# RWKV edges of a two-layer encoder trunk: the inverse's last sums and transposition ahead of the output norm and the decay sums, level copies first, key products in step 0, constant products removed

## The chip, the cores and the metric

One core of a Trainium2 chip runs the whole kernel. The metric is the device time in microseconds (us) of one execution.

## The reference, cut to what matters

The trunk has two layers over 512 positions and 1024 channels, in fp32. Each layer has a token mixer and a gated MLP with a width-3 convolution. The mixer joins latent attention (4 heads) with a bidirectional RWKV-7 group (8 heads of 64). The change touches only the second:

```
def step(state, inp):
    r_t, w_t, k_t, v_t, kk_t, a_t = inp
    sa = einsum('bhvk,bhk->bhv', state, -kk_t)
    state = state * w_t + sa[..., None] * (kk_t * a_t) + v_t[..., None] * k_t
    y = einsum('bhvk,bhk->bhv', state, r_t)
# run over the sequence forwards and backwards, y_f + y_b, then a norm per head,
# plus bonus = sum(r * k_bonus * r_k) * v, times a gate
```

## The kernel before, in words

The scan is computed in chunks of 64 positions, so a sequence is 8 chunks. Two heads and both directions are done together as one block, which gives four blocks per layer (`RB = 4`). `rwkv_round(l, cur, nxt)` runs the chunk scan of block `cur` in 8 steps `s`, and in its gaps the preparation of block `nxt = cur + 1` (`new`), the beginning of the block after that (`new + 1`, "early", while there is one) and the end of the one before (`old`, "tail"). What follows the eighth step, until the first solve of the next round, is called an edge here. Edge 0 follows round 0 (`cur == 0`), and so on; edges 0 and 1 have early work, edge 2 has none, and round 3 builds nothing. Round 0 has no tail; the attention's output norm is put in it.

Each engine has its own program of the round, in the order of its function (`rwkv_round` and `level_rest` or `edge` in the blocks of PE, ACT and DVE). Semaphores with named stages (`own(sem, instruction, "name")` and `wait_ge(sem, sem.at("name", it))`) tie them together. An engine runs its queue strictly in order, so whatever stands behind a waiting instruction waits too.

One step, by the lines of the kernel before:

- PE `scan_state` (L666 to L674) multiplies by the state; ACT `scan_state` (L1201) copies R; PE `scan_solve` (L685) multiplies by the chunk's inverse; ACT `scan_solve` (L1208) copies SA; PE `scan_update` (L695, L703) adds to state and output; DVE `scan_state` (L1783) scales the new state, called S0 to S6.
- Besides, PE `scan_gram` (L628) and DVE `scan_ring` (L1777) make a masked product G of two steps ahead; PE `scan_tokens` (L641 to L644) and ACT `scan_ring` (L1196) turn the tokens, K and T; PE `scan_values` is L651.

The chunk's inverse (a triangular 64 x 64 one for each chunk, head and direction) of the next block is made in these parts:

- PE `rwkv_triangle` (L544) makes the triangles of direction 0 in the edge and of direction 1 in step 0 of the next round, ACT `triangle` (L1137) copies them.
- DVE `inverse_in` (L1687) and `inverse_half` (L1693) bring them in, `inverse_8` (L1699 to L1707), `inverse_16_*` (L1680, L1714 to L1729) and `inverse_32_*` (L1680, L1742, L1756, L1758) double the size of what is inverted, and `inverse_out` (L1766), the stage "out", transposes the result. ACT `inverse_rows` (L1146) and `inverse_second` (L1152, L1154) copy between halves in between.
- In the edge, PE `level_turn` (L568), `level_low` (L577) and `level_join` (L589) make the last level from 32-wide blocks, with ACT's copies of the same names behind each (L1167, L1173, L1180: X, T and Z), and DVE and ACT `diagonal` (L1772, L1159). The next round's first solve needs Z.

The early work for block `new + 1` is: PE `rwkv_early` (L530) with ACT's `early_decay` (L1096) and `early_rate` (L1108, tanh); ACT `early_shift` (L1102); DVE `decay_sum` (L1624); ACT `grown` and `shrunk` (L1113, L1118, exponentials of those sums); ACT `factor` (L1123); DVE `queries` and `removals` (L1631 to L1646, the last of a direction is its stage b), `keys` (L1651, L1653) and `bonus` (L1657, L1659). The tail of the block before is PE L711, L716, L721, ACT L1221 to L1236 (a logarithm and an exponential) and DVE `tail_norm` (L1790 to L1794). The attention's output norm is PE `out_norm_sums` (L608) and ACT `out_norm_log` (L1308), at edge 0.

`keep_clock` (L561) issues three products of constants, of which nothing is used, on PE once the stage "join" is reached, in edges 1 and 2. ACT loads a table when the next function is not in the one that it holds: the logarithm and the exponential or tanh need different ones in this program.

## Time and profile before

| what | value |
|---|---|
| median of 3 runs | 1720.39 us (1717.49 to 1728.47) |
| the profiled execution | 1716.83 us, span 1714.9 us |
| busy share of the span, PE / DVE / ACT / POOL | 92% / 59% / 43% / 17% |
| chain that ended last | PE 55%, issue 29%, DVE 6%, ACT 5%, POOL 4% |
| rounds of layer 0, by S0 of round 0 to the last S of round 3 | 265.83 to 430.68 us |
| the same of layer 1 | 1095.59 to 1263.34 us |

A timeline row gives the start, the length, the engine, the line, the operation with what it writes and reads, the number of instructions, and in brackets the idle time of the engine just before it and what ended it. The granted clock in a windows row is a share of the full 2.4 GHz, so 0.50 is 1.2 GHz. The profiled execution is 3.6 us shorter than the median.

### The profile page before, as it was taken

What the parts mean: (1) busy time and instruction counts of PE and PEld (TensorE: products, weight loads), DVE (VectorE), ACT (ScalarE), POOL (GpSimd) and SP (SyncE); (2) the same over time, 40 slices, a digit from 0 to 9 for tenths busy, and PEclk for the clock granted to TensorE, in tenths of its full rate; (3) what the DMA queues carried; (4) which work ended last, traced back from release to release, by engine and by line L of the source; (5) the groups of instructions that cost most, each with busy time, mean ns of one, the idle gap of its engine ahead of it and who ended that gap; (6) DMA issues with size and microseconds to landing.
All of it is one profiled execution on the core that took longest, in us unless ns stands there. A gap on an engine that the chain in (4) does not pass through costs nothing.

```text
span 1714.9 us, 29188 instructions
## 1 busy us (share of the span) xinstructions
PE 1584.3 (92%) x11824; PEld 1174.2 (68%) x11824; DVE 1012.5 (59%) x1525; ACT 744.5 (43%) x1217; POOL 291.7 (17%) x124
## 2 busy tenths in 40 slices
PE   2899998988989999999989999998898999999997
PEld 0667446666768888888857754565666888888885
DVE  6686887785257677754344366788732644444333
ACT  3454656666343332322234554576563333333222
POOL 1233000001222212212304300000012222211220
PEclk8899999898999999999989999988999999999999
DMA  8355011000326555543204200100013222222221
GB/s 319 111 211 203 16 50 39 3 2 2 124 77 224 179 183 193 196 172 141 81 24 144 78 25 1 39 2 2 2 47 127 98 83 89 98 98 98 98 73 49
DMA packets 34657, 163.06 MB, mean 95 GB/s; under 512 B 3840, under 2 KB 4096, under 8 KB 25856
## 3 DMA queue, kind: packets, MB, share of 16 engines
q1 hardware_dynamic: 34560, 161.65, 26.7%
q8 instruction: 75, 1.23, 0.3%
q14 instruction: 22, 0.18, 0.0%
HBM read 159.54 MB, written 2.10 MB: 94 GB/s over the span
## 4 chain that ended last, share of the span: by engine, by line
PE 55%; issue 29%; DVE 6%; ACT 5%; POOL 4%; DMA 1%; POOLq 0%; DVEq 0%; ACTq 0%; SPq 0%
PE bank L514 8%; PE bank L516 8%; PE bank L515 8%; PE bank_pair L514 3%; PE bank_pair L516 3%; PE bank_pair L515 3%; POOL work_parts L2171 2%; PE bank_pair L628 2%; POOL proj_weights_parts L2166 2%; PE bank L685 1%; PE bank L874 1%; PE bank L651 1%; PE bank L666 1%; PE bank L695 1%; PE bank L907 1%
## 5 line engine op out<-in xcount | busy, mean ns | idle before, releaser
L514 PE MATMUL bank<-work_parts,y_mix_parts 128*128 128x512 f32 x792 | 314.5, 397 | 10.3 <-DVE work_parts L1887 10.3
L516 PE MATMUL bank<-work_parts 128*128 128x512 f32 x792 | 315.0, 398 | 0.0
L2166 POOL TENSOR_TENSOR proj_weights_parts<-proj_weights,proj_weights_hi_parts 128x1024 fp32r<-128x1024 f32 x54 | 131.7, 2444 | 802.1 <-ACT proj_weights_hi_parts L1049 717.3
L2171 POOL TENSOR_TENSOR work_parts<-work,y_mix_parts 128x1024 fp32r<-128x1024 f32 x66 | 159.9, 2422 | 585.0 <-ACT y_mix_parts L1053 585.0
L1900 DVE TENSOR_TENSOR work_parts<-work,y_mix_parts 128x1024 fp32r<-128x1024 f32 x66 | 165.2, 2503 | 77.1 <-ACT y_mix_parts L1053 77.1
L515 PE MATMUL bank<-work_parts,y_mix_parts 128*128 128x512 f32 x528 | 209.0, 396 | 0.0
L514 PEld LDWEIGHTS bank<-work_parts,y_mix_parts 128*128 128x128 f32 x792 | 150.0, 189 | 45.9 <-issue 11.9
L1053 ACT ACTIVATE y_mix_parts<-work 128x1024 fp32r<-128x1024 f32 x132 | 132.8, 1053 | 110.5 <-PE bank L516 51.5
L516 PEld LDWEIGHTS bank<-work_parts 128*128 128x128 f32 x792 | 149.7, 189 | 35.7
L514 PE MATMUL bank<-work_parts,proj_weights_hi_parts 128*128 128x512 f32 x272 | 112.6, 414 | 26.8 <-DVE work_parts L1887 24.4
L515 PEld LDWEIGHTS bank<-work_parts,y_mix_parts 128*128 128x128 f32 x528 | 100.4, 190 | 24.4
L516 PE MATMUL bank<-work_parts,proj_weights_parts 128*128 128x512 f32 x272 | 109.1, 401 | 0.0
L516 PE MATMUL bank_pair<-work_parts 128*128 128x512 f32 x264 | 104.5, 396 | 0.0
L514 PE MATMUL bank_pair<-work_parts,y_mix_parts 128*128 128x512 f32 x264 | 104.1, 394 | 0.0
L515 PE MATMUL bank<-mixer_inputs_parts,y_mix_parts 128*128 (+1 forms) x264 | 103.8, 393 | 0.0
L1504 ACT ACTIVATE work<-bank,params 128x512 f32<-128x512 f32 x44 | 34.3, 780 | 155.8 <-PE bank L516 155.8
L1551 DVE CUSTOM_DVE_ANT_0 work<-work,c_act 128x1024 f32<-128x1024 f32 x64 | 77.9, 1255 | 14.3 <-DMA work<-ada_dram 14.2
L515 PE MATMUL bank<-work_parts,proj_weights_hi_parts 128*128 128x512 f32 x208 | 84.0, 404 | 0.0
L1490 ACT ACTIVATE work_parts<-mixer_inputs 128x512 fp32r (+1 forms) x44 | 25.3, 623 | 133.3 <-PE bank_pair L516 133.3
L514 PEld LDWEIGHTS bank<-work_parts,proj_weights_hi_parts 128*128 128x128 f32 x272 | 52.5, 193 | 44.5 <-issue 29.0
L2093 DVE TENSOR_TENSOR mixer_inputs_parts<-mixer_inputs,work_parts 128x512 f32 (+1 forms) x44 | 28.4, 688 | 89.6 <-ACT work_parts L1490 89.6
L2100 DVE SCALAR_TENSOR_TENSOR work<-bank,params,work 128x511 f32<-128x511 f32 x44 | 33.0, 749 | 80.6 <-ACT work L1504 80.6
(300 smaller groups left out, 3066.2 us busy)
## 6 DMA issues: line engine op xcount, KB each, us to landing
work<-mlp_dram SPq DMA_DIRECT2D x66, 1024.0 KB, 5.2
work<-ada_dram SPq DMA_DIRECT2D x64, 512.0 KB, 4.3
proj_weights<-tiles_dram SPq DMA_DIRECT2D x57, 512.0 KB, 3.6
x_res<-ada_dram SPq DMA_DIRECT2D x24, 512.0 KB, 4.9
x_res<-x_dram SPq DMA_DIRECT2D x2, 2048.0 KB, 10.6
mixer_inputs<-ada_dram SPq DMA_DIRECT2D x8, 512.0 KB, 17.5
work<-mlaw_dram SPq DMA_DIRECT2D x4, 640.0 KB, 4.3
out_dram<-x_res SPq DMA_DIRECT2D x8, 256.0 KB, 2.2
```

The source lines that it names most:

```text
L514: mm(out, w_hi, x_hi, start=start, stop=False)
L515: mm(out, w_hi, x_lo, start=False, stop=False)
L516: return mm(out, w_lo, x_hi, start=False, stop=stop)
L628: last = mm(PS[3 + e][half, d * P:(d + 1) * P], BK[p][d][rows, s, h, :], ZR[p][d][rows, s, :, :].rearrange("p a t -> p (a t)"), start=True ...
L1053: F(MW_H[q][:, half], MW_IN[q][:, half], ACT.Identity).then_inc(msp_a.sem, msp_a.one(f"h{half}"))
L1504: F(CV[q], PS[2 * q][:, :], ACT.Identity, bias=col(PR, i * 2 + (PRM["conv_b"] + q)), scale=col(PR, i * 2 + (PRM["conv_w"] + NF + q))).then ...
L1551: dve.tensor_tensor_reduce(out=slots[u], in0=slots[u], in1=CACT, scale=0.5, scalar=0.0, op0=ALU.mult, op1=ALU.add, accum_out=dots[:, u:u + ...
L1900: TTT(MW_L[q][:, 1], MW_IN[q][:, 1], plain(MW_H[q][:, 1]), ALU.subtract).then_inc(msp_v.sem, msp_v.one("l1"))
L2093: TTT(rest, block, plain(ACT_H[q][:, j, :]), ALU.subtract).then_inc(act_v.sem, act_v.one(f"l{j}"))
L2100: STT(CV[q][:, 1:SEQ], PS[2 * q][:, 0:SEQ - 1], col(PR, i * 2 + (PRM["conv_w"] + 2 * first + q)), CV[q][:, 1:SEQ], ALU.mult, ALU.add).then ...
L2166: pool.tensor_tensor(ring_l[s], ring[s], plain(ring_h[s]), ALU.subtract).then_inc(spl_q.sem, spl_q.one(f"t{s}"))
L2171: pool.tensor_tensor(MW_L[q][:, 0], MW_IN[q][:, 0], plain(MW_H[q][:, 0]), ALU.subtract).then_inc(msp_q.sem, msp_q.one("l0"))
```

## The change

- DVE: `inverse_in` and `inverse_half` go from step 0 to step 1, and the later parts of the inverse are dealt out anew: `inverse_8` in steps 2 and 3, all of the first two `inverse_16` parts in step 3, `inverse_16_end` in step 4. `keys` and `bonus` are issued in step 0 of the next round in all rounds, not only in round 0. In step 7 the last sums and `inverse_out` come first, then `tail_norm` and `decay_sum`. In the edge both diagonal copies and the mask of G1 come before `queries` and `removals`.
- ACT: `inverse_rows` goes from step 1 to 2, `inverse_second` from 4 to 5, `factor` from the edge to step 0 of the next round. In the edge the output norm's logarithm, the tokens' copy and the X copies come before the early rates, and the exponentials come after the T copies.
- PE: the constant products and the wait for "x161" go; the early rate products come after the tokens (and, in edge 0, after the wait for the output norm's logarithm); the triangle of `new + 1`, direction 0, comes last in the edge, behind `level_join` and the tokens.

All names' computations are the same. How the edge after round 1 stands in each engine's queue is shown here as the programs have it; a name in these rows is the program's memory for all of a kind, so the line tells the function.

PE, edge 1 up to the first solve of round 2, before (L561 constants, L568 level turn, L628 gram 1, L651 values, L577 level low, L544 triangle, L589 level join, L641 to L644 tokens, L685 solve):

```order
L561 MATMUL bank<-constants 128x512 x3
L568 MATMUL bank<-constants,work 32x32 x32
L628 MATMUL bank_pair<-work 64x128 x8
L651 MATMUL bank<-work 64x64 x4
L577 MATMUL bank<-work 32x32 x32
L544 MATMUL bank<-work 32x64 x32
L589 MATMUL bank<-work 32x32 x32
L641 MATMUL bank<-constants,work 128x128 x2
L643 MATMUL bank<-constants,mixer_inputs 128x128
L644 MATMUL bank<-constants,work 128x128
L685 MATMUL bank<-rstd,work 64x64 x4
```

And now (L530 early rates, L561 level turn, L621 gram 1, L644 values, L570 level low, L582 level join, L634 to L637 tokens, L544 triangle, L678 solve):

```order
L530 MATMUL bank<-mixer_inputs 128x512 x2
L561 MATMUL bank<-constants,work 32x32 x32
L621 MATMUL bank_pair<-work 64x128 x8
L644 MATMUL bank<-work 64x64 x4
L570 MATMUL bank<-work 32x32 x32
L582 MATMUL bank<-work 32x32 x32
L634 MATMUL bank<-constants,work 128x128 x2
L636 MATMUL bank<-constants,mixer_inputs 128x128
L637 MATMUL bank<-constants,work 128x128
L544 MATMUL bank<-work 32x64 x32
L678 MATMUL bank<-rstd,work 64x64 x4
```

The constants are gone, the early rates stand right ahead of the level turn (before, they stood ahead of the tokens), and the triangle has moved from between level low and level join to the last place before the solve.

DVE, from the n16 products of round 1 on, before (L1790 to L1794 tail norm, L1624 decay sums, L1756 last sums, L1766 "out", L1777 mask G0, then the queries):

```order
L1680 TENSOR_TENSOR work<-work 128x1024
L1790 SCALAR_TENSOR_TENSOR squares<-mixer_inputs,params,squares 128x512
L1792 SCALAR_TENSOR_TENSOR squares<-squares,params,y_mix 128x512
L1794 TENSOR_TENSOR y_mix<-squares,bank 128x512
L1624 SCALAR_TENSOR_TENSOR work<-constants,work 128x512 x2
L1756 TENSOR_REDUCE lane_inverse<-work 128x8x8 x2
L1758 COPY lane_inverse<-lane_inverse 64x8x16
L1766 STREAM_TRANSPOSE work<-lane_inverse 64x32x32
L1777 TENSOR_TENSOR work<-bank_pair,constants 128x512
L1631 TENSOR_TENSOR work<-mixer_inputs,proj_weights_hi 128x8x63
```

And now (L1743 last sums, L1753 "out", L1777 to L1781 tail norm, L1611 decay sums, L1764 masks G0 and G1, L1759 diagonals, then the queries):

```order
L1667 TENSOR_TENSOR work<-work 128x1024
L1743 TENSOR_REDUCE lane_inverse<-work 128x8x8 x2
L1745 COPY lane_inverse<-lane_inverse 64x8x16
L1753 STREAM_TRANSPOSE work<-lane_inverse 64x32x32
L1777 SCALAR_TENSOR_TENSOR squares<-mixer_inputs,params,squares 128x512
L1779 SCALAR_TENSOR_TENSOR squares<-squares,params,y_mix 128x512
L1781 TENSOR_TENSOR y_mix<-squares,bank 128x512
L1611 SCALAR_TENSOR_TENSOR work<-constants,work 128x512 x2
L1764 TENSOR_TENSOR work<-bank_pair,constants 128x512
L1759 COPY work<-work 32x16x32 x2
L1764 TENSOR_TENSOR work<-bank_pair,constants 128x512
L1618 TENSOR_TENSOR work<-mixer_inputs,proj_weights_hi 128x8x63
```

Last sums and "out" have moved ahead of the tail norm and the decay sums, and the mask G0 stays behind all of them.

ACT, edge 0, now (L1195 the output's copy, L1295 logarithm, L1176 tokens, L1157 X copies, L1098 early rates, L1149 diagonals, L1163 T copies, L1103 and L1108 exponentials):

```order
L1195 ACTIVATE squares<-bank 128x512
L1295 ACT_TABLE_LOAD
L1295 ACTIVATE mixer_inputs<-bank,constants 128x512
L1176 ACTIVATE work<-bank 128x512
L1157 ACTIVATE work<-bank 32x512 x2
L1098 ACT_TABLE_LOAD
L1098 ACTIVATE work<-bank,derived 128x512 x2
L1149 ACTIVATE work<-work 32x16x32 x2
L1163 ACTIVATE work<-bank 32x512 x2
L1103 ACTIVATE proj_weights_hi<-work 128x512
L1108 ACTIVATE work<-work 128x512
L1103 ACTIVATE proj_weights_hi<-work 128x512
```

The rows from L1098 on stood ahead of the logarithm before (the exponentials first), without the second table load.

The diff:

```diff
@@ -553,13 +553,6 @@
                     pe.wait_ge(tl_a.sem, tl_a.at("cp", it - 2))
                 own(bon_p, mm(PS[5][:, :], head_ones, KDD[0], start=True, stop=True), "BON")
-            def keep_clock(it, stage, count):
-
-
-                pe.wait_ge(inv_v.sem, inv_v.at(stage, it))
-                for _ in range(count):
-                    mm(PS[1][:, :], ident, scan_mask, start=True, stop=True)
-
             def level_turn(it):
                 pe.wait_ge(inv_v.sem, inv_v.at("out", it))
@@ -596,10 +589,10 @@
                 scan_gram(it, 1)
                 scan_values(it, 0)
                 level_low(it)
+                level_join(it)
+                scan_tokens(it, b, 1)
                 if early:
                     rwkv_triangle(it + 1, 0)
-                level_join(it)
-                scan_tokens(it, b, 1)
             def out_norm_sums(l):
@@ -763,18 +756,15 @@
                 own(sc_p, last, "Y")
                 if build:
                     scan_gram(new, 0)
-                    if early:
-                        rwkv_early(new + 1, nxt + 1, 1)
                     pe.wait_ge(sc_a.sem, sc_a.at(f"SA{NCH - 1}", it))
                     if cur == 0:
                         out_norm_sums(l)
-                    pe.wait_ge(inv_v.sem, inv_v.at("x161", new))
                     scan_tokens(new, nxt, 0)
                     pe.wait_ge(tl_a.sem, tl_a.at("y", it))
                     if cur == 0:
                         pe.wait_ge(on_a.sem, on_a.at("ln", l))
-                    else:
-                        keep_clock(new, "join", 3)
+                    if early:
+                        rwkv_early(new + 1, nxt + 1, 1)
                     level_turn(new)
                     level_rest(new, nxt, early)
@@ -1180,16 +1170,6 @@
                     own(lev_a, F(XT[it % 2][rows, :, :, 32:64], PS[LEVEL_BANK(it) + e][rows, :].rearrange("p (d c t) -> p d c t", d=2, c=NCH),
                                  ACT.Identity), f"Z{e}")
-            def level_rest(it, early):
-
-                for q in range(2):
-                    diagonal(it, q)
-                level_low(it)
-                scan_state(it, 0)
-                if early:
-                    triangle(it + 1, 0)
-                level_join(it)
-
             def scan_ring(it, s):
                 act.wait_ge(sc_p.sem, sc_p.at(f"K{s}", it))
@@ -1248,8 +1228,10 @@
                     if s == 0:
                         scan_ring(it, 1)
                     if build and cur and s == 0:
+                        for d in D2:
+                            factor(new, nxt, d)
                         triangle(new, 1)
-                    if build and s == 1:
+                    if build and s == 2:
                         inverse_rows(new)
                     if trail and s == 1:
                         tail_square(old)
@@ -1261,7 +1243,7 @@
                         out_norm_scale(l)
                     if trail and s == 3:
                         tail_log(old)
-                    if build and s == 4:
+                    if build and s == 5:
                         inverse_second(new)
                     if early and s == 5:
                         early_decay(new + 1, nxt + 1)
@@ -1269,9 +1251,6 @@
                         tail_scale(old)
                     if early and s == 6:
                         early_shift(new + 1)
-                    if early and s == 7:
-                        grown(new + 1, 0)
-                        shrunk(new + 1, 0)
                     if not build and s in (0, 2):
                         split_tile(l, NPROJ + s // 2)
                     if not build and s in (1, 3, 5):
@@ -1282,18 +1261,26 @@
                         y_head(l, s - 1)
                         y_head(l, s)
                 tail_take(it)
-                if early:
-                    grown(new + 1, 1)
-                    shrunk(new + 1, 1)
-                    early_rate(new + 1, nxt + 1)
-                    if cur == 0:
-                        out_norm_log(l)
-                    for d in D2:
-                        factor(new + 1, nxt + 1, d)
+                if cur == 0:
+                    out_norm_log(l)
                 if build:
                     scan_ring(new, 0)
                     level_turn(new)
-                    level_rest(new, early)
+                if early:
+                    early_rate(new + 1, nxt + 1)
+                if build:
+                    for q in range(2):
+                        diagonal(new, q)
+                    level_low(new)
+                if early:
+                    for d in D2:
+                        grown(new + 1, d)
+                        shrunk(new + 1, d)
+                if build:
+                    scan_state(new, 0)
+                    level_join(new)
+                if early:
+                    triangle(new + 1, 0)
             def out_norm_square(l, i):
@@ -1809,36 +1796,35 @@
                         scan_ring(it, s + 2)
                     if build:
                         if s == 0:
-                            if cur == 0:
-                                for d in D2:
-                                    keys(new, nxt, d)
-                                bonus(new, nxt)
+                            for d in D2:
+                                keys(new, nxt, d)
+                            bonus(new, nxt)
+                        if s == 1:
                             for half in range(2):
                                 inverse_in(new, half)
                             inverse_half(new)
-                        if s == 1:
-                            inverse_8(new, 1, 5)
                         if s == 2:
-                            inverse_8(new, 5, 8)
+                            inverse_8(new, 1, 7)
+                        if s == 3:
+                            inverse_8(new, 7, 8)
                             inverse_16_first(new)
-                        if s == 3:
                             inverse_16_second(new)
-                            inverse_16_end(new)
                         if s == 4:
                             bonus_end(new, nxt)
+                            inverse_16_end(new)
                             inverse_32_first(new)
                         if s == 5:
                             inverse_32_mid(new)
                         if s == 6:
                             inverse_32_second(new)
                         if s == 7:
+                            inverse_32_end(new)
+                            inverse_out(new)
                             if trail:
                                 tail_norm(old, cur - 1)
                             if early:
                                 for d in D2:
                                     decay_sum(new + 1, d)
-                            inverse_32_end(new)
-                            inverse_out(new)
                     else:
                         if s == 0:
                             out_norm_rows(l)
@@ -1859,19 +1845,13 @@
             def edge(l, nxt, early):
                 new = l * RB + nxt
-                if early:
-                    queries(new + 1, nxt + 1, 0)
-                    removals(new + 1, nxt + 1, 0)
                 for q in range(2):
                     diagonal(new, q)
-                if early:
-                    queries(new + 1, nxt + 1, 1)
-                    removals(new + 1, nxt + 1, 1)
                 scan_ring(new, 1)
                 if early:
                     for d in D2:
-                        keys(new + 1, nxt + 1, d)
-                    bonus(new + 1, nxt + 1)
+                        queries(new + 1, nxt + 1, d)
+                        removals(new + 1, nxt + 1, d)
             def out_norm_rows(l):
```

## Rows read from the trace of the kernel before

**Rows 1.** Timeline, DVE, round 0, layer 0: start us, us, engine, line, operation [idle before]
```profile
270.01 0.75 DVE L1659 SCALAR_TENSOR_TENSOR work<-work,derived,mixer_inputs 128x512 f32<-128x512 f32 x1
...
272.97 0.29 DVE L1783 TENSOR_TENSOR rstd<-bank,chunk_ends 128x128 f32<-128x128 f32 x1
...
284.20 0.29 DVE L1783 TENSOR_TENSOR rstd<-bank,chunk_ends 128x128 f32<-128x128 f32 x1 [0.73 <-PE bank L695]
```

**Rows 2.** Timeline, PE, round 0: first products after S1
```profile
273.32 0.45 PE L666 MATMUL bank<-rstd,work 64*64 64x64 f32 x8 [3.10 <-DVE rstd L1783]
```

**Rows 3.** Windows, DVE, round 1 and edge 1 (start:end, us, busy, count, clock)
```profile
328.75:329.96 1.21, 1.13 (x3) 1.00 0.00 0
341.79:343.97 2.18, 2.11 (x5) 1.00 0.00 0
343.97:346.22 2.25, 2.25 (x4) 1.00 0.00 0
346.22:348.51 2.29, 2.00 (x4) 1.00 0.00 0
351.07:353.73 2.66, 2.63 (x8) 0.75 0.00 0
```

**Rows 4.** Windows, ACT: inverse's second part; one direction's two exponentials
```profile
330.45:332.18 1.73, 1.68 (x3) 1.00 0.04 9
345.22:346.38 1.16, 1.15 (x2) 1.00 0.00 0
```

**Rows 5.** Timeline, ACT, round 1, step 5
```profile
335.47 1.28 ACT L1096 ACT_TABLE_LOAD   x1
336.76 1.27 ACT L1096 ACTIVATE work<-bank,derived 128x512 f32<-128x512 f32 x2
337.92 0.28 ACT L1201 ACTIVATE rstd<-bank 128x128 f32<-128x128 f32 x1
```

**Rows 6.** Timeline, DVE, round 2, steps 4 and 5
```profile
379.52 0.29 DVE L1783 TENSOR_TENSOR rstd<-bank,chunk_ends 128x128 f32<-128x128 f32 x1 [1.03 <-PE bank L695]
...
380.92 2.28 DVE L1680 TENSOR_TENSOR work<-work 128x2048 f32<-128x2048 f32 x1
383.12 0.29 DVE L1783 TENSOR_TENSOR rstd<-bank,chunk_ends 128x128 f32<-128x128 f32 x1
```

**Rows 7.** Timeline, PE, edge 1
```profile
348.11 0.41 PE L641 MATMUL bank<-constants,work 128*128 128x128 f32 x2 [2.81 <-issue]
...
348.57 4.44 PE L561 MATMUL bank<-constants 128*128 128x512 f32 x6
...
357.44 1.20 PE L589 MATMUL bank<-work 32*32 32x32 f32 x64 [0.21 <-ACT work L1173]
...
360.01 0.35 PE L685 MATMUL bank<-rstd,work 64*64 64x64 f32 x5 [0.79 <-ACT work L1180]
```

**Rows 8.** Timeline, DVE: out in edges 1 and 2, and S0 after edge 1
```profile
348.51 2.08 DVE L1766 STREAM_TRANSPOSE work<-lane_inverse 64x1024 f32<-64x1024 f32 x1 [0.26 <-DVE lane_inverse L1758]
...
361.94 0.28 DVE L1783 TENSOR_TENSOR rstd<-bank,chunk_ends 128x128 f32<-128x128 f32 x1
...
392.54 2.06 DVE L1766 STREAM_TRANSPOSE work<-lane_inverse 64x1024 f32<-64x1024 f32 x1 [0.26 <-DVE lane_inverse L1758]
```

**Rows 9.** Timeline, ACT: T copies in edges 0 and 1
```profile
306.37 1.21 ACT L1173 ACTIVATE work<-bank 32x512 f32<-32x512 f32 x2 [0.62 <-PE bank L577]
...
356.18 1.21 ACT L1173 ACTIVATE work<-bank 32x512 f32<-32x512 f32 x2 [0.20 <-PE bank L577]
```

**Rows 10.** Timeline, PE: level join and first solve of edge 0, first solve of edge 2
```profile
308.13 1.92 PE L589 MATMUL bank<-work 32*32 32x32 f32 x64
...
311.42 0.59 PE L685 MATMUL bank<-rstd,work 64*64 64x64 f32 x6 [0.33 <-ACT work L1180]
...
404.75 0.55 PE L685 MATMUL bank<-rstd,work 64*64 64x64 f32 x5 [0.33 <-ACT work L1180]
```

**Rows 11.** Windows of one microsecond, PE, edge 0
```profile
308.00:309.00 1.00, 1.00 (x40) 0.50 0.00 0
```


## The prediction

> **What bounds the kernel now.** I read the page first, then one-microsecond and longer windows for the clock, then the timelines of TensorE (PE), VectorE (DVE) and ScalarE (ACT) through both layers' four RWKV rounds. The change touches nothing else (no DMA, nothing on SyncE or GpSimd), so some 360 of the 1714.9 us are at stake. A round of eight steps is a chain: state products (PE), copy R (ACT), solve (PE), copy SA (ACT), update (PE), decay S (DVE, L1783). An edge is the passage from one round to the next: the last part of the triangular inverse on DVE, its transposition ("out", L1766), the level products on PE with their copies on ACT, the first solve. What to look for in each place is who is late. In round 0, DVE: the decay S1 starts at 272.97, right after the key products and the inverse's input transposes; PE idled 3.10 us for it [rows 1, 2]. In round 1's step 5, ACT: a table load and the early decay run until 338.0, and R6 follows with no idle time [rows 5]. In round 2's step 4, DVE: its big product ends when S5 starts [rows 6]. In an edge, first "out", then PE, which is still busy with the constant products when "out" is ready, then the copies [rows 7 to 9]. I write a + for time lost; layer 1 repeats the pattern within tenths unless I say so.
>
> **Round 0: −3.3 us per layer.** The inverse's input (transposes and copy) moves from step 0 to step 1, so S1 can start when the bonus products end: 270.76 instead of 272.97, −2.2 [rows 1]. DVE then has some 3.2 us in step 1, 3.3 in step 2, 3.75 in step 3, against 11.23 for these three steps before (S1 to S4 [rows 1]); 10.2 is −1.0 more, also because PE's long idle time goes, after which its clock had fallen. Bounds −2.2 to −3.3; I take −3.3, since each step's DVE work is from its own rows.
>
> **Rounds 0 and 1: +3.3 per layer.** The three ACT copies of the inverse's second part (1.73 [rows 4]) move from step 4 to step 5, in front of the table load and the early decay. In step 4 ACT had idle time behind them; in step 5 it has none before R6 [rows 5]. R6 is on the chain, and steps 6 and 7 wait for it link by link, so nothing gives it back: +1.7 in round 1, +1.6 in round 0. Bounds 0 (if PE were late by as much) and +3.4.
>
> **Table loads: +0.8 in round 1, the rest in the edge.** The output norm's logarithm now comes before the early rates (tanh), so edge 0 loads a table between them, and round 1's tail must load the logarithm's again: 1.28 each [rows 5], in the second less the 0.4 of the copy that leaves step 1 there. In round 2 that copy's leaving gives 0.4 back. For the four added loads, 5.1 us by the row, the Trainium skill (ScalarE: Activation LUTs, What ACT_TABLE_LOAD costs) has about 1.28 us for the load itself, with which the row agrees, and a drain of 1.38 more; by that rule the sum would be 5.5 larger. The trace has the first activation 0.01 us behind the load [rows 5], so the row's price stands.
>
> **Round 2: +0.9 per layer.** Step 4 on DVE gets the end of the 16-wide inverse (1.21 [rows 3]) beside the mask, the bonus and the 2.28 us product. S4 to S5 was 3.60, without idle time [rows 6]; it becomes 4.9: +1.3, less the 0.4 above. In rounds 0 and 1 this step lasts 5.0 anyway, as PE waits there for the bonus to issue the early decay's products, and hides it. Bounds −0.4 and +0.9.
>
> **Edge 0: +2.5 per layer.** The output norm's sums and logarithm hold the level transposes as before, so the earlier "out" gives nothing here. On ACT, table load 1.28, early rates 1.26 and the two diagonal copies 1.28 now come between the transposes' copies (done 304.0) and the T copies: these start at 307.8 instead of 306.37 [rows 9], +1.4. Behind them stand four exponentials (2 × 1.16 [rows 4]) before R0 and the Z copies. The next block's triangle, which PE now issues after the tokens and ahead of the first solve, waits for b0: first exponential 0.6 after the T copies' end (309.0), then 2.66 of DVE [rows 3], 312.3; triangle 1.1 to 1.9; solve at 313.4 to 314.2 instead of 311.42 [rows 10]. ACT then copies that triangle (1.1) ahead of SA0: +0.4. Bounds +1.4 (the triangle hidden) and +3.2.
>
> **Edge 1: +0.3 per layer.** Here the change does what it is shaped for. With the n16 products done at 341.8, last sums and join 2.29 [rows 3] and "out" 2.08 [rows 8] end at 346.2, not 350.6. PE is free then, for the constant products, which held it until 353.0 (348.57 + 4.44 [rows 7]), are gone: the level transposes start 6.8 earlier. But the next thing in PE's queue, gram 1, waits for DVE's mask G0, and in front of that now stand tail norm 2.18 and decay sums 2.25 [rows 3]: 350.6, mask done 351.2. Level-low ends 353.4, its copies (1.2 [rows 9]) 354.7 instead of 357.4: only 2.7 of 6.8 is left. Then exponential 0.6 and 2.66 of DVE give b0 at 358.0, triangle to 359.1, solve 359.2 instead of 360.01 [rows 7]; the triangle's copies eat most of that, S0 at 361.2 instead of 361.94 [rows 8]: −0.7 with PE at 2.4 GHz. At 1.2 GHz the 32-wide level products take 1.92 instead of 1.20 [rows 7, 10], and low, join and triangle add up to 1.9: +1.2. Before, layer 1 paid part of it already. Value between: +0.3.
>
> **Edge 2: −2.6 per layer.** No early work stands here. "Out" ends 392.4 instead of 394.6 [rows 8] and no constant products follow. G0 waits only for the tail norm: mask done 395.2, level-low ends 397.4 to 398.1, copies 1.2, join 1.2 to 1.9, Z copies 1.2, solve 401.4 to 402.8 instead of 404.75 [rows 10]: −2.0 to −3.3.
>
> **Clock in the steps after an edge: +0.4 per layer.** Edge 0's granted clock was 0.50 (1.2 GHz) around the level products [rows 11], after several short idle times. In edge 1 PE was idle for 2.81 and fell during the constant products [rows 7]; those ran at half speed, and it was back at full speed for the level products of layer 0. In the new order PE idles 3.9 us between the transposes and gram 1, so the fall comes later, onto real work; a step 0 at half clock costs about 1 us. Bounds 0 and 1.5. The Trainium skill (TensorE: Matmul & The Clock Gate, What's actually happening) says that the throttled state is the default and activity releases it, which speaks against dropping the constant products; taken alone it would give the half-clock rival below, and edge 0, busy but with small tiles, agrees.
>
> **Sum.** Per layer −3.3 + 3.3 + 0.8 + 2.5 + 0.3 + 0.9 − 2.6 + 0.4 = +2.3, so +4.6 for two. On the profiled execution (1716.8 for a span of 1714.9) that is 1721.4; on the median, 3.6 above it, 1725.0. A new median may lie anywhere between, and I take 1723. The low ends of all terms add to −11, the high ends to +15.
>
> **Rivals.**
> 1. The edges pay in full (faster). If G0 did not gate, edge 1 would gain the 6.8 of the earlier transposes and edge 2 about 4.5; with round 0's 3.3 and the ACT copies hidden, 2 × 14.6 = 29, from the 1718.4 under my 1723: 1689. For it: PE does stand still there. Against: the queue order on DVE is fixed, and G0 stands behind 4.4 us of work. Chance 0.04.
> 2. Moved copies and triangle are hidden. R6 is not late and the first solve does not wait for b0: 3.3 + 1.7 less per layer, −10: about 1713. For it: slack of tenths on PE in step 5. Against: ACT has no idle time before R6 [rows 5]. Chance 0.22.
> 3. Half clock in the edges. Terms of edges 1 and 2 at their upper bounds and 1.5 in the steps after: +2.6 per layer: about 1728. For it: edge 0 [rows 11]. Chance 0.22.
> 4. The clock stays down far into each round (slower by more than 1%). In PE's timeline a full-speed step lasts 3.1 us, the one after round 0's idle time 4.4. If the fall starts with the idle time before gram 1 and lasts four steps in each of the six edges, that is 6 × 4 × 1.3 = 31, less the 8 that edges pay now, on 1723: 1746. It decides from three such steps on. Against: steps keep PE busy, and after edge 0 it was back within step 0. Chance 0.04.
> My forecast has the remaining 0.48.
>
> **Numbers.** 1% is 17 us, about what a measurement of this kernel can tell from no change. Forecast and rivals 2 and 3 lie within it, nearly whole. The range 1710 to 1734 holds them and leaves out rivals 1 and 4. Faster by over 1%: 0.05; within: 0.90; slower by over 1%: 0.05.
>
> **What would show it.** In the profile after: S1 of round 0 starts with no idle time behind the bonus products; R6 of rounds 0 and 1 with no idle time behind the early decay, step 5 to 6 about 1.7 longer; in edge 1 "out" some 2.2 after the n16 products, then an idle PE until the mask G0; a triangle's wait for b0 ahead of the first solve; two table loads more per layer; from one round's S6 to the next's 5.2 more over edge 0 and round 1, 1.4 more over edge 1 and round 2, 2.6 less over edge 2 and round 3. I am wrong if the first solve comes right behind the tokens, if R6 has idle time before it, or if the granted clock is 1.00 through an edge, or 0.50 for several steps.

## The result, and the profile after

| | median us | executions |
|---|---|---|
| before, on the same chip | 1717.62 (1712.55 to 1728.47) | 20 |
| after | 1731.82 (1724.44 to 1739.18) | 20 |

The ratio is 1.0083, 95% interval 1.0069 to 1.0098: 14.2 us slower, 8.8 above the forecast of 1723.0, inside the range and within 1%. The profiled executions have spans of 1714.9 and 1732.3 us, 17.4 apart, so the stages below show 3 us more than the medians do.

First the size by stage. The starts of DVE's decay S (S0 to S6 of a round, L1783 before, L1770 after), read from the timeline, cut each layer into rounds (S0 to S6) and edges (S6 to the next S0). In brackets is the time at half clock, added up from windows of one microsecond on PE. All are us of the profiled executions, layer 0 / layer 1.

| | before | after | after minus before | expected |
|---|---|---|---|---|
| round 0 | 26.6 (3) / 26.7 (3) | 25.2 (0) / 25.1 (0) | -1.4 / -1.5 | -1.7 |
| edge 0 and round 1 | 47.4 (10) / 47.3 (10) | 53.6 (13) / 53.9 (14) | +6.2 / +6.6 | +5.2 |
| edge 1 and round 2 | 46.3 (3) / 48.9 (10) | 50.2 (17) / 50.4 (17) | +4.0 / +1.5 | +1.4 |
| edge 2 and round 3 | 44.6 (10) / 45.0 (10) | 45.7 (17) / 45.8 (17) | +1.1 / +0.8 | -2.6 |
| sum | 164.9 (27) / 167.8 (34) | 174.7 (48) / 175.2 (48) | +9.9 / +7.4 | +2.3 |

Round 0 came out as priced. The other lines are above their price, and in each of them the time at half clock grew. The last line hides two parts in layer 0: edge 2 is 1.5 shorter, and round 3 behind it 2.6 longer, with 6 us at half clock where before had none. One window over layer 0's rounds shows the clock as a whole. Before and after (start:end, us, busy, count, granted clock):

```profile
265.00:440.00 175.00, 152.78 (x2930) 0.92 0.03 10
```
```profile
265.00:440.00 175.00, 145.59 (x2846) 0.86 0.03 10
```

VectorE of after, timeline (start us, us, engine, line, operation [idle before]); round 0, then edge 1:

```profile
270.72 0.28 DVE L1770 TENSOR_TENSOR rstd<-bank,chunk_ends 128x128 f32<-128x128 f32 x1
...
291.06 0.29 DVE L1770 TENSOR_TENSOR rstd<-bank,chunk_ends 128x128 f32<-128x128 f32 x1 [1.83 <-PE bank L688]
...
348.92 2.04 DVE L1753 STREAM_TRANSPOSE work<-lane_inverse 64x1024 f32<-64x1024 f32 x1 [0.26 <-DVE lane_inverse L1745]
...
352.39 0.69 DVE L1781 TENSOR_TENSOR y_mix<-squares,bank 128x512 f32<-128x512 f32 x1
352.99 2.33 DVE L1611 TENSOR_TENSOR_SCAN work<-constants,work 128x512 f32<-128x512 f32 x2
355.24 0.67 DVE L1764 TENSOR_TENSOR work<-bank_pair,constants 128x512 f32<-128x512 f32 x1
```

S1 of round 0 follows the bonus products with no idle time, 2.2 us earlier than in [rows 1]. S6, though, was kept waiting by PE. "Out" of edge 1 now ends near 351, ahead of the tail norm, and the mask G0 (355.24) stands behind it all. Counted from the round's S6 (344.66), "out" ends after 6.3 us and the mask after 11.3, both within 0.1 of the prediction's working.

ScalarE of after, timeline; round 0 step 5, edge 0 (303.86 to 307.75), round 1 step 5:

```profile
286.57 1.29 ACT L1144 ACTIVATE work<-lane_inverse 64x256 f32<-64x256 f32 x2
287.89 1.26 ACT L1086 ACTIVATE work<-bank,derived 128x512 f32<-128x512 f32 x2
289.05 0.28 ACT L1181 ACTIVATE rstd<-bank 128x128 f32<-128x128 f32 x1
...
303.86 1.28 ACT L1098 ACT_TABLE_LOAD   x1
305.16 1.26 ACT L1098 ACTIVATE work<-bank,derived 128x512 f32<-128x512 f32 x2
306.45 1.28 ACT L1149 ACTIVATE work<-work 32x512 f32<-32x512 f32 x2
307.75 1.20 ACT L1163 ACTIVATE work<-bank 32x512 f32<-32x512 f32 x2
...
340.27 1.28 ACT L1086 ACT_TABLE_LOAD   x1
341.57 1.26 ACT L1086 ACTIVATE work<-bank,derived 128x512 f32<-128x512 f32 x2
342.72 0.28 ACT L1181 ACTIVATE rstd<-bank 128x128 f32<-128x128 f32 x1
```

In both rounds R6 (L1181) stands right behind the early decay, with the inverse's second part (L1144, in round 1 alike) ahead of it: the link of [rows 5], 1.7 longer. In edge 0 the load, the early rates and the diagonals stand between the X copies and the T copies, which start 16.7 behind S6; before it was 13.9 ([rows 9], 306.37). (Of the rows that the section on the change lists from L1098 on, only the early rates and the exponentials stood ahead of the logarithm before; the diagonals and the T copies stood behind it.)

TensorE of before, timeline, edge 0 (the output norm's sums, the level transposes):

```profile
297.14 3.70 PE L608 MATMUL bank<-mixer_inputs,constants 128*128 128x512 f32 x8
...
301.71 1.09 PE L568 MATMUL bank<-constants,work 32*32 32x32 f32 x32 [0.43 <-ACT mixer_inputs L1308]
```

TensorE of after, timeline; end of round 0, edge 0 (to 314.31), edge 1:

```profile
289.38 0.45 PE L678 MATMUL bank<-rstd,work 64*64 64x64 f32 x8 [1.63 <-ACT rstd L1181]
...
295.56 4.66 PE L601 MATMUL bank<-mixer_inputs,constants 128*128 128x512 f32 x8
...
302.11 1.10 PE L561 MATMUL bank<-constants,work 32*32 32x32 f32 x32
...
309.00 1.92 PE L582 MATMUL bank<-work 32*32 32x32 f32 x64 [3.68 <-ACT work L1163]
...
312.45 1.93 PE L544 MATMUL bank<-work 64*32 64x64 f32 x64 [0.49 <-DVE work L1633]
314.31 0.50 PE L678 MATMUL bank<-rstd,work 64*64 64x64 f32 x5
...
353.22 2.04 PE L530 MATMUL bank<-mixer_inputs 64*128 64x512 f32 x2 [2.70 <-DVE y_mix L1781]
355.20 1.88 PE L561 MATMUL bank<-constants,work 32*32 32x32 f32 x32
357.01 1.13 PE L621 MATMUL bank_pair<-work 64*64 64x128 f32 x16
...
358.69 1.92 PE L570 MATMUL bank<-work 32*32 32x32 f32 x64
...
361.90 1.92 PE L582 MATMUL bank<-work 32*32 32x32 f32 x64 [1.29 <-ACT work L1163]
...
365.35 1.93 PE L544 MATMUL bank<-work 64*32 64x64 f32 x64 [0.49 <-DVE work L1633]
367.21 0.58 PE L678 MATMUL bank<-rstd,work 64*64 64x64 f32 x5
```

The triangle's wait for b0 (the last of direction 0's `removals`, L1633) ahead of the first solve is there in both edges. What the prediction does not have is the row at 353.22. The early rates' second product waits for the tail norm's last product on DVE, the stage "gt", because both use the same bank (`rwkv_early` waits for "gt" where `d == 1`), and the level transposes stand behind it in the queue. They start at 355.2, 4.2 after "out". The join, 1.20 in [rows 7], takes 1.92.

The clock, in windows on PE:

```profile
289.00:290.00 1.00, 0.49 (x10) 1.00 0.00 0
...
291.00:292.00 1.00, 1.00 (x22) 0.50 0.00 0
...
352.00:353.00 1.00, 0.00 (x0) 0.57 0.00 0
...
369.00:370.00 1.00, 1.00 (x40) 0.89 0.06 16
```

It falls right behind the new idle time of 1.63 at the end of round 0, and again in PE's idle time at 352, from where it stays at half until S0 of round 2.

### The profile page after: what moved, and what is told of

Read it like the earlier page. It is cut to its first block, busy times and chain, and to the rows that moved or that the text cites. A ratio compares the mean times of both kernels' runs of the same rounds, so it can differ in the third digit from the quotient of the medians.

```text
span 1732.3 us, 29140 instructions
## 1 busy us (share of the span) xinstructions
PE 1584.9 (91%) x11800; PEld 1177.4 (68%) x11800; DVE 1010.8 (58%) x1525; ACT 749.1 (43%) x1221; POOL 292.3 (17%) x124
## 3 DMA queue, kind: packets, MB, share of 16 engines
q1 hardware_dynamic: 34560, 161.65, 26.6%
## 4 chain that ended last, share of the span: by engine, by line
PE 52%; issue 29%; DVE 8%; ACT 6%; POOL 4%; DMA 1%; POOLq 0%; DVEq 0%; ACTq 0%; SPq 0%
PE bank L514 8%; PE bank L516 8%; PE bank L515 7%; PE bank_pair L514 3%; PE bank_pair L516 3%; PE bank_pair L515 3%; POOL work_parts L2151 2%; POOL proj_weights_parts L2146 2%; PE bank_pair L621 1%; PE bank L678 1%; PE bank L864 1%; PE bank L530 1%; PE bank L897 1%; PE bank L544 1%; PE bank L774 1%
## 5 line engine op out<-in xcount | busy, mean ns | idle before, releaser
L514 PEld LDWEIGHTS bank<-work_parts,y_mix_parts 128*128 128x128 f32 x792 | 149.9, 189 | 46.2 <-issue 11.9
```

The lines of the kernel that those rows point to most:

```text
L514: mm(out, w_hi, x_hi, start=start, stop=False)
```

## The experiments

Twelve kernels, each timed beside the kernel before, in 5 to 12 executions. The ratios are to before, with their 95% intervals; the change itself has 1.0083 in that measure. The edits shown are cut to the lines that carry them. The expectations set two theories against each other: "late links" (the moved ACT copies ahead of R6 and the new waits in the edges make the loss) and "clock" (TensorE's time at 1.2 GHz makes it).

**1. The rounds of after with the edges of before** (step 7 of DVE and the constant products count as edge; some lines stand for many).

```diff
+                    if cur:
+                        keep_clock(new, "join", 3)
                     level_turn(new)
...
-                            inverse_32_end(new)
-                            inverse_out(new)
                             if trail:
                                 tail_norm(old, cur - 1)
                             if early:
                                 for d in D2:
                                     decay_sum(new + 1, d)
+                            inverse_32_end(new)
+                            inverse_out(new)
```

> The changed kernel's rounds (key products in step 0, the inverse's parts dealt out anew) with the edges of before (last sums and out behind tail norm and decay sums, early rates and exponentials first, triangle before level join, constant products back). Both theories put most of the loss into the edges. Theory of the late links: against before, round 0 is some 1.5 us shorter, round 1 1.7 longer (no extra table loads here), round 2 1.2 longer, the edges slightly shorter as DVE no longer carries the key products there: 0 to +3 us against before, 11 to 14 below the changed kernel. Theory of the clock (the loss comes from PE at 1.2 GHz once the constant products are gone): also near before, with some 30 us of half clock in each layer instead of 48.

Measured: 1716.79 us, 0.9989 [0.9973, 1.0006]. With the edges of before the whole loss of 14 is gone, and beside those edges the rounds' changes neither cost nor gain in sum. This does not put the loss on the edges alone: experiment 4 wins 11 of it back by an edit in the rounds. Its two layers also hold the cleanest reading of the clock, shown in the last section.

**2. The constant products again, ahead of the early rates in edges 1 and 2.**

```diff
+                    if cur:
+                        keep_clock(new, "join", 3)
                     if early:
                         rwkv_early(new + 1, nxt + 1, 1)
```

> The changed kernel with the three constant products back in edges 1 and 2, but placed where PE idles now, between the tokens and the early rates. Theory of the late links: the critical waits (tail norm's last product, mask G0, b0) stay where they are; time within 2 us of the changed kernel, +12 to +16 against before. Theory of the clock: half clock falls from 48 us a layer to 35 or less and the time by 5 us or more, to +9 or less.

Measured: 1728.28, 1.0063 [1.0042, 1.0084], 3.5 less than after by the ratios. Its interval and after's overlap. In its trace 72 us of the two layers are at half clock instead of 96, and they take 7.8 less. So the removal seems to cost some 3.5 here, a quarter of the loss, but that is not clear of the noise, and the time lies outside what either theory had (+12 to +16, or +9 and less).

**3. The triangle of direction 0 in step 0, beside direction 1's.**

```diff
                     if s == 0 and build and cur:
+                        rwkv_triangle(new, 0)
                         rwkv_triangle(new, 1)
```

> The changed kernel with the triangle of direction 0 (PE product and ACT copies) moved from the end of the edge into step 0 of the next round, beside direction 1. Late links: in edges 0 and 1 the first solve no longer waits for b0 nor for the triangle, and SA0 not for its copies: 2.5 to 3.5 us less per edge, about 1 of it given back in step 0; four edges: 5 to 9 below the changed kernel, +5 to +9 against before. Clock: within 2 us of the changed kernel.

Measured: 1741.76, 1.0137 [1.0115, 1.0158]: 9 slower than after, and a miss of the expectation. TensorE and ScalarE of this kernel, timeline, step 0 of round 1:

```profile
321.76 1.93 PE L544 MATMUL bank<-work 64*32 64x64 f32 x64 [1.28 <-ACT work L1126]
```
```profile
320.54 1.07 ACT L1126 ACTIVATE work<-bank 64x512 f32<-64x512 f32 x2 [1.21 <-PE bank L544]
```

The second direction's products wait for ACT's copy of the first (`rwkv_triangle` waits for "B01" where `d == 1`). The step (S0 to S1) takes 10.2 instead of 5.6. Edges 0 and 1 got only 1.3 to 2.8 shorter by the triangle's going, where 2.5 to 3.5 were expected.

**4. The inverse one step earlier again, within after's rounds.**

```diff
-                    if build and s == 5:
+                    if build and s == 4:
                         inverse_second(new)
...
                         if s == 2:
-                            inverse_8(new, 1, 7)
+                            inverse_8(new, 1, 8)
                         if s == 3:
-                            inverse_8(new, 7, 8)
                             inverse_16_first(new)
                             inverse_16_second(new)
+                            inverse_16_end(new)
                         if s == 4:
                             bonus_end(new, nxt)
-                            inverse_16_end(new)
```

> The changed kernel with the 8-wide part wholly in step 2, the 16-wide part wholly in step 3 and its ACT copies back in step 4, ahead of no early decay. Late links: R6 of rounds 0 and 1 is 1.7 earlier and S5 of round 2 1.3 earlier, steps 2 and 3 lose 0.4 to 0.9 in exchange; 4 to 8 below the changed kernel, +6 to +10 against before, and round 0 ends at full clock (1.00 where it is 0.50 now). Clock theory: the end of round 0 back at full clock gives at most 2 us; +12 or more.

Measured: 1719.27, 1.0017 [1.0003, 1.0031], 11 less than after by the ratios, where 4 to 8 were expected. ScalarE and TensorE, timeline, round 0 step 5:

```profile
287.39 1.26 ACT L1086 ACTIVATE work<-bank,derived 128x512 f32<-128x512 f32 x2
288.54 0.28 ACT L1181 ACTIVATE rstd<-bank 128x128 f32<-128x128 f32 x1
```
```profile
288.87 0.45 PE L678 MATMUL bank<-rstd,work 64*64 64x64 f32 x8
```

The step from S5 to S6 is 3.21 (after: 4.92), in round 1 3.85 (5.64), and round 2's S4 to S5 is 3.60 again (4.89). PE has no idle time before R6's solve. Rounds 0, 1 and 2 are 1.0, 1.2 and 1.0 shorter in layer 0 and 0.9, 1.6 and 1.1 in layer 1, 7 in all. The trace shows more than the medians, 16.7 for the two layers, and the time at half clock is 75 us instead of 96. Round 3, which the edit does not touch, is 2.4 and 2.8 shorter, with 0.6 and 0 us at half instead of 6. So the rest most likely came with the clock; no run separates it.

**5. The early rates behind the level transposes in edge 1** (out of the way of the "gt" wait).

```diff
-                    if early:
+                    if early and cur == 0:
                         rwkv_early(new + 1, nxt + 1, 1)
                     level_turn(new)
+                    if early and cur:
+                        rwkv_early(new + 1, nxt + 1, 1)
```

> The changed kernel with the early rates' products of edge 1 behind the level transposes instead of ahead of them, so that the transposes no longer stand behind the wait for the tail norm's last product. Late links: in edge 1 the transposes start when out is ready (4 us earlier), but gram 1 still waits for the mask G0, so the level products start only 1.1 us earlier; two edges, 2 to 3 us below the changed kernel, +11 to +13 against before. If the new wait itself held the edge, it would be 4 us per edge, 8 below. Clock theory: the same, and half clock in edge 1 stays near 17 us.

Measured: 1727.57, 1.0058 [1.0037, 1.0079], 4.3 less than after by the ratios, with intervals that overlap; 2 to 3 were expected. Edge 1 is 1.0 shorter in each layer, as the late links have it (1.1). The mask G0 still stands behind the norm and the sums.

**6. The mask G0 right behind "out", and the early rates of edge 1 behind level low.**

```diff
                             inverse_out(new)
+                            scan_ring(new, 0)
                             if trail:
                                 tail_norm(old, cur - 1)
...
                 level_low(it)
+                if early and b > 1:
+                    rwkv_early(it + 1, b + 1, 1)
```

> The changed kernel with DVE's mask G0 ahead of the tail norm and the decay sums, and the early rates of edge 1 (products and ACT) behind level low. Late links: in edge 1 nothing of DVE's 4.4 us stands before gram 1 now; level low about 4.5 us earlier, first solve about 6 us earlier than in the changed kernel; edge 2 gains 1.5; edge 0 nothing: 12 to 16 below the changed kernel, -2 to +3 against before. Clock theory: PE idles as long in all, only elsewhere, so half clock and time stay within 4 us of the changed kernel.

Measured: 1722.96, 1.0025 [1.0011, 1.0040], 10 less than after by the ratios, short of the 12 to 16 expected. Edge 1 takes 21.7 and 19.9 (after 24.9, 25.0), edge 2 17.0 and 18.6 (19.4, 19.4). TensorE, timeline, edge 1:

```profile
353.18 1.09 PE L561 MATMUL bank<-constants,work 32*32 32x32 f32 x32 [1.59 <-DVE work L1757]
354.20 0.77 PE L623 MATMUL bank_pair<-work 64*64 64x128 f32 x16
```

The transposes now start when "out" is done, and gram 1 follows them without a gap. So both waits were real: the one for the mask, which the prediction had, and the one for "gt", which it did not.

**7. The kernel of experiment 1 with the edit of experiment 4.**

> Edges of before, key products in step 0, and the inverse's parts dealt out as in e4. Late links: round 0 is 2.4 us shorter than before, rounds 1 and 2 about equal, the edges without the key products up to 0.5 shorter: 5 to 8 below before, and 5 to 8 below e1. Clock theory: as e1, near before.

Measured: 1707.24, 0.9938 [0.9917, 0.9959]: 11 under before and 9 under experiment 1 by the ratios, more than the 5 to 8 expected. Round 0 is 2.4 shorter than before in both layers, as expected.

**8. Experiments 4 and 6 together, and in edge 0 the early rates ahead of the logarithm** (so that no table load stands between the X and the T copies).

```diff
                 if cur == 0:
+                    early_rate(new + 1, nxt + 1)
                     out_norm_log(l)
```

> e4 and e6 together, and in edge 0 the early rates ahead of the output norm's logarithm. If the links are what costs, the gains add: e4's 12.5 and e6's 14 below the changed kernel, and some 3 in edge 0: 24 to 30 below the changed kernel, -10 to -16 against before. If part of e4's gain was only the clock's, which the edges lose again, it stays between -4 and +2.

Measured: 1712.95, 0.9973 [0.9958, 0.9988], 19 less than after by the ratios, where 24 to 30 were expected. Experiments 4 and 6 gave 11 and 10 alone, so the two mends add up within the intervals, and what the third part brought does not show in the total. It is faster than before and 5.7 above experiment 7 in the median; their intervals just touch.

**9. Experiment 7 without the constant products.**

> The faster kernel of e7 (edges of before, rounds with the copies moved back) without its constant products. In its layer 0 they hold TensorE until 353.7 while 'out' ended at 351.2. Theory A (the products only keep the clock up, and their loss brings half clock): the transposes start 2.5 earlier in each of edges 1 and 2, but transposes, level low, triangle and join take up to 0.7 to 0.8 more each at half clock, and the steps after up to 1.5: -1 to +1.5 for each of four edges, so 1704 to 1713 us, and more than 20 us at half clock per layer. Theory B (the products only hold the engine): -2.5 for each of four edges, 1697 to 1700 us.

Measured: 1711.26, 0.9962 [0.9943, 0.9981]. The interval overlaps that of experiment 7, so a total cost is not settled, but theory B's 1697 to 1700 is out. The stages show what the products did. Edges 1 and 2 take 23.5 + 20.7 in both layers (29 us of that at half clock) against 21.8 + 18.4 and 22.5 + 18.5 (7 and 8 at half). Its trace, windows on PE, edge 1:

```profile
347.00:349.00 2.00, 2.00 (x37) 0.50 0.03 8
...
351.00:353.00 2.00, 2.00 (x80) 0.50 0.00 0
```

PE is busy throughout, at half clock. The transposes do start when "out" is done, and what that gains is lost in the slower products behind. Yet the two layers together take 322.2 against 321.4 in experiment 7, for that kernel spends time at half clock elsewhere: its round 3 takes 25.1 and 26.4 with 3 and 6 us at half, against 23.7 and 23.8 with next to none. Whether that comes with the constant products or by chance is open.

**10 and 11. Last sums, "out" and mask first, as the change wanted, in the kernel of experiment 7, without and with the constant products.**

```diff
+                            inverse_32_end(new)
+                            inverse_out(new)
+                            scan_ring(new, 0)
                             if trail:
                                 tail_norm(old, cur - 1)
                             if early:
                                 for d in D2:
                                     decay_sum(new + 1, d)
-                            inverse_32_end(new)
-                            inverse_out(new)
```

> As e9, and on VectorE the last sums, 'out' and the mask G0 stand ahead of tail norm and decay sums in step 7 (the change's own idea, with the mask that it left behind). Theory (the mask was what held the gain back): 'out' comes 4.4 (edge 1) and 2.2 (edge 2) earlier, gram 1 does not wait; edge 2 gains about 2 more than in e9, edge 1 as long as b0 (4.4 + 2.7 behind) allows 0 to 2, edge 0 loses 0 to 2 as the decay sums come 4.7 later: 1698 to 1708 us, 3 to 6 less than e9. Rival (the early work behind is the bound, not 'out'): within 2 us of e9.

> As e10, with the constant products kept. They start at the stage 'join' and take 2.2 at full or 4.4 at half clock, so they end 0.1 to 2.3 behind 'out'. If the clock is what they are worth: faster than e10 by up to 4 us and less time at half clock; if they only hold TensorE: slower than e10 by 1 to 8 us. 1700 to 1710 us.

Measured: 1726.41, 1.0048 [1.0031, 1.0065], and 1724.57, 1.0045 [1.0029, 1.0061]: 19 and 18 more than experiment 7 by the ratios, far outside both expectations. Experiment 11, ScalarE and TensorE, timeline:

```profile
299.77 0.63 ACT L1112 ACTIVATE proj_weights_hi<-work 128x512 f32<-128x512 f32 x1 [5.44 <-DVE work L1620]
...
305.05 0.69 ACT L1304 ACTIVATE mixer_inputs<-bank,constants 128x512 f32<-128x512 f32 x1
```
```profile
305.84 1.86 PE L567 MATMUL bank<-constants,work 32*32 32x32 f32 x32 [5.27 <-issue]
...
353.93 2.04 PE L530 MATMUL bank<-mixer_inputs 64*128 64x512 f32 x2 [3.85 <-DVE y_mix L1790]
```

With the exponentials still at the head of ACT's edge, the decay sums' place behind "out" holds ACT for 5.44 (0.60 in experiment 7), the logarithm with it, and PE for 5.27: edge 0 takes 26.8 instead of 19.9 and 18.0. In edge 1 the "gt" wait is there again, 3.85 long. Edge 2 has neither and falls to 17.1.

**12. The same order in edge 2 alone.**

```diff
+                            if not early:
+                                inverse_32_end(new)
+                                inverse_out(new)
+                                scan_ring(new, 0)
                             if trail:
                                 tail_norm(old, cur - 1)
                             if early:
                                 for d in D2:
                                     decay_sum(new + 1, d)
-                            inverse_32_end(new)
-                            inverse_out(new)
+                                inverse_32_end(new)
+                                inverse_out(new)
```

> The kernel of e7, with last sums, 'out' and the mask G0 ahead of the tail norm in edge 2 alone, where no early work stands behind them; edges 0 and 1 stay as in e7. In e11, which has this in all edges, edge 2 took 17.1 us (S6 to S0) against 18.4 and 18.5 in e7, while edges 0 and 1 lost 6.8 to 8.8 and 3.0 to 3.5. Theory (the loss of e10 and e11 sits in the wait of ScalarE's exponentials for the decay sums and in the early products' wait for the tail norm; edge 2 has neither): 1.3 less per layer, so 1704.6, 1702 to 1707 us. Rival (where in the round the clock falls decides more than the link): anything from 1703 to 1712, with edge 2 not under 18 us.

Measured: 1697.15 (1696.19 to 1704.23), 0.9878 [0.9859, 0.9896], the fastest of all and 1.2% under before. Edge 2 takes 16.4 and 17.1. TensorE and VectorE, timeline:

```profile
388.72 2.74 PE L560 MATMUL bank<-constants 128*128 128x512 f32 x6
391.39 1.10 PE L567 MATMUL bank<-constants,work 32*32 32x32 f32 x32
```
```profile
388.53 2.04 DVE L1762 STREAM_TRANSPOSE work<-lane_inverse 64x1024 f32<-64x1024 f32 x1 [0.26 <-DVE lane_inverse L1754]
```

The constant products here run while DVE transposes, at full clock, and hold PE for only 0.8 behind "out" (390.6). The median is 10 below experiment 7, by the ratios too, where 2.6 were expected. In the traces edge 2 is 2.0 and 1.4 shorter than in experiment 7, and the two layers 5.1. The profiled execution was the slowest of the five (1704.2, inside the expected 1702 to 1707), so no trace shows where the others won more; that stays open.

## Why the prediction was right, and where it was wrong

The time stayed within 1% and in the range. Its size was missed: +14.2, where the sum said +4.6. That it fell inside the range is in part luck. The high ends of the terms, given as +15 in sum, make 6.8 a layer (−2.2 + 3.4 + 0.8 + 3.2 + 1.2 + 0.9 − 2.0 + 1.5) and 13.6 for two, and the measured +14.2 is past that. By its own steps:

- **Round 0, -3.3 with +1.6 for R6: right.** -1.4 and -1.5 against -1.7. Experiment 4 shows the R6 part by itself: the link is 1.7 to 1.8 long in the trace. Rival 2, that it is hidden, is out.
- **Table load and R6 in round 1, +2.5: right in both parts.** R6's step is +1.8 and the step with the table load (S1 to S2, 3.13 to 3.88) +0.75, so nothing beyond the load's own 1.28 shows there. The round is +1.9 and +2.1, for its step 0 no longer begins at half clock.
- **Round 2, +0.9: right in kind.** S4 to S5 went from 3.60 to 4.89, as said. Over the round it is +1.2 in layer 0 and -0.5 in layer 1, where before had paid for the clock.
- **Edge 0, +2.5: under-sized.** +4.3 and +4.5. T copies, b0, triangle and solve came in the order foreseen. Missed is that R6, late by 1.6, also idles PE. The clock fell behind that idle time, the output norm's sums took 4.66 instead of 3.70, and the level transposes start 11.1 behind S6 instead of 9.3 (302.11 after 291.06, 301.71 after 292.45). These 1.8 us are as much as the whole miss. That the idle time is what made the clock fall is not shown; in the last section it falls once behind such an idle time and once not.
- **Edge 1, +0.3: wrong step.** The step read "the level transposes start 6.8 earlier". They started 2.6 earlier, measured from S6 (10.5 instead of 13.2 us behind it), for the working never asked what the early rates' second product waits for. The wait for the mask was right, and to 0.1 us. Edge 1 was +2.8 and +2.0. In layer 0 the first solve came 22.6 behind S6, where the working at 2.4 GHz had 19.4: 1.0 of that is the "gt" wait, as gram 1 starts 12.4 behind S6 instead of 11.4; 1.4 is gram 1 to the end of level low at half clock, 3.6 instead of 2.2; the rest is the triangle, 1.93 instead of some 1.1. Experiment 5 shows the 1.0 by itself, and experiment 6, without either wait, is 3.2 and 5.1 shorter in edge 1.
- **Edge 2, -2.6: wrong in size.** -1.5 and +0.9. The mask released gram 1 9.0 behind S6, as worked out (9.1). But gram 1 to the end of level low took 3.6 at half clock, where the working left 2.2 to 2.9, and layer 1 of before had passed this edge with only 4 us at half clock.
- **Round 3: no term.** +2.6 in layer 0 and -0.1 in layer 1, with 6 us at half clock in both; before had that in layer 1 only.
- **Clock, +0.4: the term that was most under-sized.** The time at half clock went from 61 to 96 us over both layers. At the 0.3 us per us of the last section, that is an estimated 10 us, of which edge 1's term held 1.0 per layer (+0.3 in place of -0.7) and this term 0.4. Rival 3, half clock in the edges, described what happened better than my forecast did. The Trainium skill (TensorE: Matmul & The Clock Gate, What's actually happening) names the throttled clock as the default, which activity releases. Experiment 9 agrees that edge 1 without the constant products is mostly throttled, 15.8 against 3.4 us at half in layer 0; but PE was busy there at half clock, as in [rows 11], so that it is busy did not by itself release it.

What the change's idea lacked is shown from both sides. "Out" first pays where nothing waits behind the work it overtakes (edge 2, experiment 12). Where early work stands there, it loses with the exponentials in their old place (experiments 10, 11), and with them moved it still loses by the "gt" wait and the mask (experiments 5, 6). Even with all of that mended it brought no more than the old edges with the rounds mended (8 against 7). How the loss of 14 divides into late links and clock is not settled: each edit that shortened a link also changed the time at half clock.

## What to carry to other kernels

When an instruction is moved ahead in a queue, list its own waits first, those for a reused bank too: what it waits for, all behind it now wait for. A reordering may pay in one instance of a repeated stage and lose in the others, so try it by instance. Filler products on an idle TensorE kept its clock up in their own edges (7 and 8 us at half against 29 without, experiments 7 and 9), but no pair of kernels here (7 and 9, 11 and 10, 2 and after) settles a gain in total. If they stay, they should end about when the next real input comes, as in experiment 12, so move them with that input.

## What I had not expected of the hardware

The same instructions in the same order, with the same idle time before them, ended at either clock. Experiment 1's edge 0 is the same code in both layers. TensorE, timeline, the solve of R6 and the output norm's sums in layer 0 and in layer 1:

```profile
291.02 0.45 PE L684 MATMUL bank<-rstd,work 64*64 64x64 f32 x8 [1.64 <-ACT rstd L1190]
...
297.32 3.70 PE L607 MATMUL bank<-mixer_inputs,constants 128*128 128x512 f32 x8
...
1118.72 0.45 PE L684 MATMUL bank<-rstd,work 64*64 64x64 f32 x8 [1.64 <-ACT rstd L1190]
...
1127.02 5.07 PE L607 MATMUL bank<-mixer_inputs,constants 128*128 128x512 f32 x8
```

And the windows from S6 to S0 of both:

```profile
292.63:310.54 17.91, 15.08 (x364) 1.00 0.01 3
1120.57:1142.74 22.17, 19.66 (x362) 0.73 0.01 1
```

An idle time of 1.64 us came before both. Once the clock held, once it fell, and the edge took 17.9 or 22.2. That is 4.3 us for 11.9 at half clock, 0.36 for each. The edge 0 of experiments 7, 9 and 12, again one code, gives 18.0, 18.3 and 17.9 at full clock, and 19.4 with 3.4, 19.9 with 7.8 and 21.4 with 11.0 us at half: some 0.4, 0.25 and 0.32. Hence the 0.3 used above, an estimate from edge 0 alone. Over all rounds and edges the two layers of experiment 1 took 162.3 us with 17 at half clock and 174.3 with 48, which is 0.39. What decides whether the clock falls was not found, and it limits what a single profiled execution can tell here: experiment 12's trace lies 7 us above its median.
